# Sample's output product in column pairs, one backward scan per head, and a new order of the opening items

### Which function is being tuned?

```python
def layer(x, pool_hist, n_valid, S0, g_pre_mix, w_in, w_pool, pool_scale, lb, g_hg_norm,
          w_out, g_post_mix, g_pre_ffn, w_gate, w_up, w_down, g_post_ffn):
    h = rmsnorm(x, g_pre_mix)                       # D_MODEL 1024
    u, zq, zf, zi, zg = jnp.split(h @ w_in, 5, axis=-1)   # 512 columns each
    y_pool = pool_mix(u_ext, n_valid, w_pool, pool_scale) # window means over 2, 4, 8, 16 frames
    q = jax.nn.silu(zq)
    fgate = lb + (1.0 - lb) * jax.nn.sigmoid(zf)
    kin = (1.0 - lb) * jax.nn.sigmoid(-zf)
    S1, o = hgrn_run(S0, to_heads(q), to_heads(kin), to_heads(zi), to_heads(jnp.log(fgate)))
    o = rmsnorm(o.transpose(0, 2, 1, 3), g_hg_norm).reshape(B, L, D_HG)
    y_hg = o * jax.nn.silu(zg)
    x = x + rmsnorm(jnp.concatenate([y_pool, y_hg], axis=-1) @ w_out, g_post_mix)
    h2 = rmsnorm(x, g_pre_ffn)
    f = (jax.nn.silu(h2 @ w_gate) * (h2 @ w_up)) @ w_down  # D_FF 2816
    return x + rmsnorm(f, g_post_ffn), new_pool, S1

def hgrn_chunk(S0, q, k, v, logf):     # 4 heads x 128, per 64-frame chunk
    b = jnp.cumsum(logf, axis=2)
    decay = jnp.exp(b[:, :, :, None, :] - b[:, :, None, :, :])  # causal pairs only
    attn = jnp.einsum('bhtk,bhsk,bhtsk->bhts', q, k, decay)
    o = attn @ v + (q * jnp.exp(b)) @ S0
    S1 = jnp.exp(b_last)[..., None] * S0 + (k * jnp.exp(b_last - b)).T @ v
    return S1, o
```

### What does the change do?

Three parts of the code and the order of the opening are changed.

1. `F` of the sample tile: for each of 8 contraction chunks there are now two matmuls of 256 columns, one into partitions 0 to 63 and one into 64 to 127, where there was one of 512 columns into partitions 0 to 63. ScalarE's sum of squares and VectorE's copy out read both halves, and VectorE adds the two sums.
2. `GB` of a head: four backward scans of 64 steps and one of 512, each from its own reset values, become one scan of 512 steps with a reset every 64. `kH` is read from its first halves; these halves are then multiplied by `mid`, the decay of the block between, to give the second factor.
3. `HO`, the store of the prompt's final state, stands behind the last up product and no longer at the end of the list.
4. `START` has a new order. The diff shows only its first and last lines; the items themselves are the same.

```diff
@@ START (the list of items up to the output product of tile 3)
-    ("N1S", 1, 0), ("N1S", 1, 1), ("N1R", 1, 0), ("N1R", 1, 1), ("N1S", 1, 2), ("N1S", 1, 3), ("N1C", 1, 0),
-    ("N1C", 1, 1), ("N1R", 1, 2), ("N1T", 1, 0), ("N1C", 1, 2), ("N1T", 1, 1), ("N1T", 1, 2), ("N1R", 1, 3),
-    ("N1C", 1, 3), ("N1T", 1, 3), ("W", 1, "f", 0), ("W", 1, "f", 1), ("W", 1, "f", 2), ("W", 1, "q", 0),
-    ("GA", 1, 0), ("N1S", 0, 0), ("N1R", 0, 0), ("W", 1, "f", 3), ("N1C", 0, 0), ("GB", 1, 0), ("W", 1, "q", 1),
-    ("GA", 1, 1), ("GB", 1, 1), ("XL", 2), ("W", 1, "q", 2), ("W", 1, "v", 0), ("N1T", 0, 0), ("GA", 1, 2),
-    ("W", 1, "v", 1), ("W", 1, "v", 2), ("W", 1, "g", 0), ("GB", 1, 2), ("W", 1, "g", 1), ("WPT",), ("W", 0, "f", 0),
-    ("W", 1, "q", 3), ("GA", 1, 3), ("GB", 1, 3), ("W", 0, "q", 0), ("W", 0, "q", 1), ("GA", 0, 0), ("W", 1, "v", 3),
-    ("W", 1, "u", 0), ("W", 1, "u", 1), ("A", 1, 0), ("O", 1, 0), ("NK", 1, 0), ("E", 1, 0), ("NK", 1, 1),
...
-    ("G", 2, 19), ("N1R", 4, 3), ("U", 2, 18), ("U", 2, 19), ("G", 2, 20), ("G", 2, 21), ("N1C", 4, 2), ("N1T", 4, 2),
-    ("N1C", 4, 3), ("U", 2, 20), ("N1T", 4, 3), ("Z", 3, 3), ("U", 2, 21), ("FQ", 3, 0),
+    ("N1S", 1, 0), ("N1S", 1, 1), ("N1R", 1, 0), ("N1R", 1, 1), ("XL", 2), ("N1S", 1, 2), ("N1S", 1, 3),
+    ("N1C", 1, 0), ("N1C", 1, 1), ("N1R", 1, 2), ("N1C", 1, 2), ("N1R", 1, 3), ("N1C", 1, 3), ("N1T", 1, 0),
+    ("N1T", 1, 1), ("N1T", 1, 2), ("N1T", 1, 3), ("W", 1, "f", 0), ("W", 1, "f", 1), ("W", 1, "f", 2),
+    ("W", 1, "q", 0), ("GA", 1, 0), ("W", 1, "q", 1), ("GB", 1, 0), ("N1S", 0, 0), ("W", 1, "f", 3), ("N1R", 0, 0),
+    ("N1C", 0, 0), ("W", 1, "v", 0), ("W", 1, "v", 1), ("GA", 1, 1), ("GB", 1, 1), ("W", 1, "q", 2), ("W", 1, "q", 3),
+    ("GA", 1, 2), ("GB", 1, 2), ("W", 1, "v", 2), ("N1T", 0, 0), ("W", 0, "q", 0), ("W", 0, "f", 0), ("W", 1, "v", 3),
+    ("GA", 1, 3), ("GB", 1, 3), ("W", 1, "g", 0), ("W", 1, "g", 1), ("W", 0, "f", 1), ("W", 1, "u", 0), ("GA", 0, 0),
+    ("NK", 1, 0), ("E", 1, 0), ("W", 0, "q", 1), ("W", 1, "u", 1), ("P", 1, 0), ("A", 1, 0), ("W", 1, "u", 2),
...
+    ("N1C", 4, 3), ("N1T", 4, 1), ("N1T", 4, 2), ("Z", 3, 3), ("G", 2, 21), ("U", 2, 20), ("U", 2, 21), ("OY", 3, 3),
+    ("TL", 3, 3), ("FQ", 3, 0), ("N1T", 4, 3),
@@ -299,7 +300,7 @@
     out += second[second.index(("F", 3, 0, 0)):]
     for p in range(3, NT + 1):
         out += cycle(p, NT)
-    out.append(("HO",))
+    out.insert(out.index(("U", NT, NFC - 1)) + 1, ("HO",))
     return place_stores(out, NT)
 
 
@@ -379,7 +380,7 @@
     th = [sb(f"th{i}", [128, TT + 1], F32) for i in range(3)]
     tR = sb("tR", [128, TT], F32)
     tA = sb("tA", [128, TT], F32)
-    tB = sb("tB", [128, TT // 2], F32)
+    mid = sb("mid", [128, 4], F32)
     tE1 = sb("tE1", [128, TT], F32)
     qf_p = sb("qf", [128, 4, TT], BF16)
     nkT_p = sb("nkT", [128, 4, TT], BF16)
@@ -937,6 +938,13 @@
                     q.wait_ge(S["tl_evac"], no("TL", t, j))
                 sv = weights(it).rearrange("p (k n) -> p k n", k=8)
                 take(it)
+                if t == 0:
+                    for kc in range(8):
+                        for c in range(2):
+                            ins = h.matmul(bank(it)[64 * c:64 * c + 64, 0:256], aF_s[:, kc, :], sv[:, kc, 256 * c:256 * c + 256],
+                                           start=(kc == 0), stop=(kc == 7), skip_group_check=True, tile_position=(0, 64 * c))
+                    ins.then_inc(S["f_full"], 1)
+                    continue
                 for kc in range(8):
                     ins = h.matmul(bank(it)[0:P, :], yT_of(t)[:, kc, j * 128:j * 128 + P], sv[:, kc, :],
                                    start=(kc == 0), stop=(kc == 7))
@@ -1107,6 +1115,12 @@
                 q.wait_ge(S["f_full"], no("F", t, j, 1))
                 free_junk(it)
                 b0 = bank_of[("F", t, j, 0)]
+                if t == 0:
+                    h.activation(junk[0:64, 0:512].rearrange("p (a n) -> p a n", a=2), psum[0:64, b0:b0 + 2, 0:256], AF.Square,
+                                 accum_out=stat_of(0)[0:64, 36:37])
+                    h.activation(junk[64:128, 0:512].rearrange("p (a n) -> p a n", a=2), psum[64:128, b0:b0 + 2, 0:256], AF.Square,
+                                 accum_out=stat_of(0)[64:128, 37:38]).then_inc(S["f_sq"], 1)
+                    continue
                 h.activation(junk[0:P, :], psum[0:P, b0:b0 + 2, :].rearrange("p a n -> p (a n)"), AF.Square,
                              accum_out=stat_of(t)[0:P, 36 + j:37 + j]).then_inc(S["f_sq"], 1)
             elif k == "N2S":
@@ -1263,22 +1277,18 @@
                     continue
                 n = tile_gate[(t, hd)]
                 dend = tE1[:, :].rearrange("p (j b t) -> p j b t", j=4, b=4)[:, :, :, CH - 1]
-                last = tA[:, :].rearrange("p (j t) -> p j t", j=4)[:, :, 127]
-                h.reciprocal(last, dend[:, :, 1])
-                h.reciprocal(qtab[:, hd, :, 0:5:4], dend[:, :, 0:3:2]).then_inc(S["gb_end"], 1)
-                q.wait_ge(S["gb_end"], 3 * n - 2)
-                for j in range(4):
-                    lo = 128 * j
-                    ins = h.tensor_tensor_scan(tB[:, 64 * j:64 * j + 64][:, ::-1], f[:, lo + 64:lo:-1], tA[:, lo + 127:lo + 63:-1],
-                                               0.0, ALU.mult, ALU.max)
-                ins.then_inc(S["gb_end"], 1)
-                q.wait_ge(S["gb_end"], 3 * n - 1)
-                h.reciprocal(last, dend[:, :, 3]).then_inc(S["gb_rec"], 1)
+                reset = tA[:, :].rearrange("p (j a t) -> p j a t", j=4, a=2)[:, :, :, 63]
+                h.reciprocal(reset, dend[:, :, 1:4:2])
+                h.reciprocal(qtab[:, hd, :, 0:5:4], dend[:, :, 0:3:2])
+                h.tensor_tensor(mid[:, :], dend[:, :, 1], dend[:, :, 2], ALU.mult).then_inc(S["gb_rec"], 1)
                 q.wait_ge(S["gb_rec"], gn + 1)
                 h.tensor_tensor_scan(tE2[:, ::-1], f[:, TT:0:-1], tA[:, ::-1], 0.0, ALU.mult, ALU.max).then_inc(S["gb_end"], 1)
+                q.wait_ge(S["gb_end"], 2 * n - 1)
+                r3 = tE2[:, :].rearrange("p (j t) -> p j t", j=4)[:, :, 0:64]
                 h.scalar_tensor_tensor(kH[:, 4 * hd:4 * hd + 4, :], f[:, 0:TT].rearrange("p (j t) -> p j t", j=4)[:, :, 0:64],
-                                       1.0, tB[:, :].rearrange("p (j t) -> p j t", j=4), ALU.subtract, ALU.mult)
-                q.wait_ge(S["gb_end"], 3 * n)
+                                       1.0, r3, ALU.subtract, ALU.mult)
+                h.tensor_tensor(r3, r3, mid[:, :].unsqueeze(2).to_broadcast([128, 4, 64]), ALU.mult).then_inc(S["gb_end"], 1)
+                q.wait_ge(S["gb_end"], 2 * n)
                 h.scalar_tensor_tensor(nkT_p[:, hd, :], f[:, 0:TT], 1.0, tE2[:, :], ALU.subtract,
                                        ALU.mult).then_inc(S["gb_nk"], 1)
             elif k == "A":
@@ -1364,6 +1374,16 @@
                 if t <= 1:
                     q.wait_ge(S["st_misc"], 64)
                     q.wait_ge(S["e_pool"], 4)
+                if t == 0:
+                    h.tensor_copy(stat_of(0)[0:64, 38:39], stat_of(0)[64:128, 37:38]).then_inc(S["d_hi"], 1)
+                    q.wait_ge(S["d_hi"], 1)
+                    h.tensor_tensor(stat_of(0)[0:64, 39:40], stat_of(0)[0:64, 36:37], stat_of(0)[0:64, 38:39],
+                                    ALU.add).then_inc(S["d_hi"], 1)
+                    gm = gpm_bc[:, :].rearrange("p (a n) -> p a n", a=2)
+                    h.tensor_tensor(fb[0:64, c0:c0 + 2, 0:256], psum[0:64, b0:b0 + 2, 0:256], gm[0:64, :, 0:256], ALU.mult)
+                    h.tensor_tensor(fb[0:64, c0:c0 + 2, 256:512], psum[64:128, b0:b0 + 2, 0:256], gm[64:128, :, 256:512],
+                                    ALU.mult).then_inc(S["f_evac"], 1)
+                    continue
                 if t == 2 and j == 0:
                     q.wait_ge(S["f_x"], no("FR", 0, 0))
                 if t >= 3 and j < 2:
@@ -1417,7 +1437,7 @@
                     if t == 0:
                         h.tensor_scalar(stat_of(0)[0:64, 52:53], stat_of(0)[64:128, 50:51], stat_of(0)[64:128, 51:52], DEPS,
                                         ALU.add, ALU.add).then_inc(S["d_hi"], 1)
-                        q.wait_ge(S["d_hi"], 1)
+                        q.wait_ge(S["d_hi"], 3)
                     h.tensor_scalar(stat_of(t)[0:P, 56 + j:57 + j], stat_of(t)[0:P, 48 + 2 * j:49 + 2 * j],
                                     stat_of(t)[0:P, 49 + 2 * j:50 + 2 * j], stat_of(0)[0:64, 52:53] if t == 0 else DEPS,
                                     ALU.add, ALU.add).then_inc(S["d_ss"], 1)
@@ -1535,7 +1555,9 @@
             elif k == "FQ":
                 t, j = it[1], it[2]
                 q.wait_ge(S["f_sq"], no(*it))
-                rstd(t, 36 + j, 40 + j, 44 + j, 1, DEPS, S["f_e"], no(*it), S["f_rstd"])
+                if t == 0:
+                    q.wait_ge(S["d_hi"], 2)
```

(3 more changed lines are left out.)

### Where does the old version spend its time?

One profiled execution on the slowest core, in us unless ns is written; L12 is line 12 of the kernel. 1 busy time (PEld: TensorE's weight loads), 2 busy tenths in 40 slices (PEclk: granted clock), 3 DMA queues, 4 the chain that ended last, 5 costly groups with the idle time before them and its releaser, 6 DMA issues.

```text
span 2763.5 us, 43953 instructions; the slowest of 8 cores (2756.9 to 2763.5 us)
## 1 busy us (share of the span) xinstructions
PE 2717.0 (98%) x14156; PEld 1273.8 (46%) x14156; DVE 1490.5 (54%) x2639; ACT 872.1 (32%) x2010; POOL 652.6 (24%) x1160
## 2 busy tenths in 40 slices
PE   6899999999999999999999999999999999999998
PEld 3455444444444444444444444444444444444443
DVE  5564555556564564555556564564555556564422
ACT  4643333233233323323233232323333233232211
POOL 5532212213131221312213131221312212131100
PEclk9999999999999999999999999999999999999999
DMA  9599786666657665676666657565575666656553
GB/s 187 167 227 218 187 252 181 215 177 194 201 158 236 175 216 166 181 230 175 215 178 194 199 159 238 172 217 169 177 235 176 215 175 194 197 162 203 160 189 118
DMA packets 255995, 531.08 MB, mean 192 GB/s; under 512 B 183983, under 2 KB 186893, under 8 KB 208826
## 3 DMA queue, kind: packets, MB, share of 16 engines
q1 hardware_dynamic: 243450, 471.63, 56.3%
q0 software_dynamic: 12320, 56.63, 8.6%
HBM read 453.91 MB, written 59.34 MB: 186 GB/s over the span
## 4 chain that ended last, share of the span: by engine, by line
PE 95%; DMA 2%; issue 1%; ACT 1%; DVE 1%; POOL 0%; DVEq 0%; SPq 0%; POOLq 0%; ACTq 0%
PE psum L956 44%; PE psum L991 21%; PE psum L810 11%; PE psum L941 8%; PE psum L816 8%; DMA ring<-w_in 1%; DMA ring<-w_down 1%; PE psum L898 1%; PE psum L913 1%; PE psum L886 1%; DMA wdn_s<-ring 0%; PE psum L967 0%; DMA early<-xs 0%; PE psum L861 0%; PE psum L863 0%
## 5 line engine op out<-in xcount | busy, mean ns | idle before, releaser
L956 PE MATMUL psum<-actF,ring 128*128 128x512 bf16 x5568 | 1232.3, 379 | 1.0 <-DVE hT L1390 0.8
L956 PEld LDWEIGHTS psum<-actF,ring 128*128 128x128 bf16 x5568 | 536.0, 98 | 618.4 <-issue 1.6
L991 PE MATMUL psum<-ring,hT 128*128 128x512 bf16 x2816 | 633.5, 379 | 1.1 <-DVE fb L1414 1.1
L1390 DVE TENSOR_TENSOR hT<-sgate,psum 128x512 bf16<-128x512 bf16 x352 | 240.9, 685 | 580.7 <-PE psum L956 580.5
L1135 ACT ACTIVATE sgate<-psum 128x512 bf16<-128x512 f32 x352 | 210.2, 597 | 863.4 <-PE psum L956 840.3
L991 PEld LDWEIGHTS psum<-ring,hT 128*128 128x128 bf16 x2816 | 274.9, 98 | 333.6 <-issue 3.4
L1458 POOL TENSOR_SCALAR stat<-stat 128x1 f32<-128x1 f32 (+1 forms) x260 | 74.0, 285 | 1201.6 <-ACT junk L1094 662.2
L810 PE MATMUL psum<-actT,ring 128*128 128x512 bf16 x1472 | 340.6, 382 | 2.7 <-DVE actT L1204 1.5
L816 PE MATMUL psum<-ring,actT 128*128 128x512 bf16 x1024 | 234.8, 379 | 2.4 <-ACT th L1045 2.0
L810 PEld LDWEIGHTS psum<-actT,ring 128*128 128x128 bf16 x1472 | 144.3, 98 | 178.6 <-issue 9.1
L941 PE MATMUL psum<-ring,yT 128*128 128x512 bf16 x960 | 210.3, 379 | 0.0
(11 more groups left out here) (210 smaller groups left out, 2383.4 us busy)
## 6 DMA issues: line engine op xcount, KB each, us to landing
ring<-wgu_s SPq DMA_DIRECT2D x168, 1024.0 KB, 6.8
ring<-win_s SPq DMA_DIRECT2D x70, 1024.0 KB, 5.3
ring<-wdn_s SPq DMA_DIRECT2D x60, 1024.0 KB, 5.7
xb<-x SPq DMA_DIRECT2D x64, 512.0 KB, 10.0
ring<-wout_s SPq DMA_DIRECT2D x30, 1024.0 KB, 6.2
y<-xb POOLq DMA_DIRECT2D x60, 512.0 KB, 7.9
ring<-wdn_s SPq DMA_DIRECT2D x30, 768.0 KB, 4.4
ring<-w_gu POOLq DMA_DIRECT2D x6, 1024.0 KB, 16.8
```

The costliest lines, as they stand in the source:

```text
L956: ins = h.matmul(bank(it)[:, 0:T], sv[:, 0 if k == "G" else 1, kc, lo:lo + 128], actF_of(t)[:, kc, 0:T], start=(kc == 0), stop=(kc == 7))
L991: ins = h.matmul(bank(key)[0:P, :], hT_of(t)[:, fc, j * 128:j * 128 + P], sv[:, f, :], start=(fc == 0), stop=(fc == NFC - 1))
L1390: h.tensor_tensor(hT_of(t)[:, fc, 0:T], sgate[g % 2][:, 0:T], bank(it)[:, 0:T], ALU.mult).then_inc(S["u_hm"], 1)
```

### How fast was the old version?

| what | value |
|---|---|
| time, median of 2 runs | 2763.3 us (2762.93 to 2763.68) |
| the profiled execution's own time | 2765.07 us |
| its span, slowest core | 2763.5 us |
| spans of the eight cores | 2756.9 to 2763.5 us |
| TensorE busy (PE) | 2717.0 us, 98% |
| VectorE busy (DVE) | 1490.5 us, 54% |
| ScalarE busy (ACT) | 872.1 us, 32% |
| GpSimd busy (POOL) | 652.6 us, 24% |
| mean granted TensorE clock, this core | 0.997 |
| chain that ended last | PE 95%, DMA 2%, issue, ACT and DVE 1% each |

### What was expected?

The prediction took TensorE to bound the kernel and summed 2763.3 - 1.4 (sample's output product) - 1.2 (the end) - 3.0 (new order, with the backward scan booked in it) = 2757.7 us, range 2751 to 2764.5.

### Faster or slower?

Change in run time: +0.64%.

| | before | after |
|---|---|---|
| median of all runs | 2765.6 us | 2783.6 us |
| ratio after to before | | 1.0064 (95% interval 1.0044 to 1.0083) |
| span of the profiled run, slowest core | 2763.5 us | 2781.0 us |
| spans of the eight cores | 2756.9 to 2763.5 us | 2766.3 to 2781.0 us |
| TensorE busy, slowest core | 2717.0 us | 2705.1 us |

The kernel became slower by 0.64%, some 18 us, where 5.6 us less was forecast. The ratio leaves out executions in which the cores of one die ran at a lower clock; the medians of the first row don't.

What follows compares the result with a forecast made beforehand.

Steps and rivals of the forecast that it cites:

- sample's output product: Sample tile's output product: 16 matmuls of 512 columns become 32 of 256 in column pairs, 3.8 to 2.4 us, 1.4 us gained.
- the earlier store of the state: At the kernel's end: with the state's store gone ahead, the last two row stores leave sooner, 1.2 us gained.
- the new order of the opening: Opening, 20 to 160 us: TensorE idles 16 us and loses about 3 us by its clock; 3 us gain booked, wide uncertainty.
- The way to the other side: Opening: transposes and gate results asked earlier than ScalarE delivers, new stalls of 8 us, reduced clock; about 2769 us, 0.2% slower.
- The backward scan: Per head, 1.9 us of scans go, a multiply of at most 0.58 us comes; VectorE loses about 85 us, mostly slack.
- That nothing of the middle would move: Middle stretch: TensorE busy 500.00 of 500.00 us and a steady tile's item order unchanged, so nothing there can move.

### Why was the prediction wrong?

The forecast was 2757.7 us, from three gains: 1.4 us from sample's output product, 1.2 us from the earlier store of the state, 3 us from the new order of the opening. The measured median was 2783.6 us, ratio 1.0064.

**The step that failed is the new order, booked as a gain of 3 us.** The order alone, put into the kernel before, made it slower by a ratio of 1.0089 (1.0055 to 1.0123), 20 us by the medians and 25 us by the ratio. The rest of the change without the order gave 0.9987 (0.9973 to 1.0001), some 4 us less. So the new order is the main cause of the loss. The forecast had read 16 us of TensorE's idle time and 3 us of clock in the opening as a stock from which a new order could only draw. But idle time of the old order says nothing about what the new one does. A reader of the order has to ask, for each moved item, what stands behind it in each engine's queue.

It lost the time in four places, three large ones and a small one. Each is an engine that works its list in turn and stood at one item while the item that TensorE needed was further back:

1. Sample's copy out of PSUM stood behind the backward scan of tile 2's first head. VectorE after the change, slowest core:

```profile
139.68 1.28 DVE L1400 SCALAR_TENSOR_TENSOR xb<-fb,stat,xb 128x1024 f32<-128x1024 f32 x1 [2.75 <-POOL stat L1480]
140.88 0.20 DVE L1281 RECIPROCAL tA<-tE 128x8 f32<-128x8 f32 x1
...
141.29 1.23 DVE L1285 TENSOR_TENSOR_SCAN fb<-th,tA 128x512 f32<-128x512 f32 x1
142.62 1.01 DVE L1288 SCALAR_TENSOR_TENSOR kH<-th,fb 128x256 bf16<-128x256 f32 x1
143.56 0.83 DVE L1290 TENSOR_TENSOR fb<-fb,mid 128x256 f32<-128x256 f32 x1
144.51 0.69 DVE L1292 SCALAR_TENSOR_TENSOR nkT<-th,fb 128x512 bf16<-128x512 f32 x1
...
146.25 0.69 DVE L1384 TENSOR_TENSOR fb<-psum,gpm_bc 64x512 f32<-64x512 f32 x1
```

   VectorE first waits 2.75 us for GpSimd, then runs 4.3 us of the scan's chain, and frees the banks at 146.9 us. TensorE's next input projection of tile 2 waited 5.8 us for them. The scan stood ahead of that copy in the old order too, but there the rows' product before it had waited 0.17 us only, the chain began at 135.1 us, and the copy was done by 143.5 us, with no wait of TensorE behind it. The kernel before, slowest core:

```profile
133.87 1.28 DVE L1380 SCALAR_TENSOR_TENSOR xb<-fb,stat,xb 128x1024 f32<-128x1024 f32 x1 [0.17 <-DVE fb L1371]
135.07 0.17 DVE L1267 RECIPROCAL tA<-tE 128x4 f32<-128x4 f32 x1
...
142.30 1.22 DVE L1371 TENSOR_TENSOR fb<-psum,gpm_bc 64x1024 f32<-64x1024 f32 x1 [1.25 <-ACT junk L1110]
```

   With the scan moved behind the copy the wait was 1.2 to 1.4 us, and a new one of 2.0 us came right behind it: the stretch from tile 1's output product to its first gate product fell from 47.0 to 45.8 us.

2. The casts of gate and up blocks 3 and 5, which GpSimd issues from memory to the scratch copy, were issued 8 and 12 us later (130.5 and 155.8 us, where it was 122.5 and 144.0). The cast of block 5, before and after, slowest core of each:

```profile
144.03 0.59 POOL L1490 DMA_DIRECT2D wgu_s<-w_gu  x1
155.80 0.54 POOL L1510 DMA_DIRECT2D wgu_s<-w_gu  x1
```

   SyncE can load a block back only when its cast has landed: at 164.7 us before, and the load was issued at 164.7; at 183.1 us after, and the load was issued at 184.7. By then it stood behind the load of tile 3's rows as well. The chain of waits after the change, slowest core, goes by these rows:

```profile
139.61 14.57 DMA xb<-w_gu
...
154.23 27.60 DMA wgu_s<-xb
...
184.66 22.68 DMA ring<-wgu_s
...
207.59 1.86 PE psum L975 x32
```

   It runs from the cast load of block 0 over its store, which frees the room for tile 3's rows, to block 5's load, which lands at 207.3 us. Five cores of eight waited 6.9 to 8.1 us for it; on them the stretch from tile 1's first gate product to tile 3's output product took 8 to 12.5 us longer than the 270.4 us of before, on the other three 0.5 to 2.2 us, and 1.7 us of that is work that the new order moved into it. Moving only the row load behind the block's load did not help: the block was then issued at 181.2 us, when its cast had landed, and ScalarE and with it TensorE waited for the rows instead. With the other moves made and the two casts back at 125 and 142 us as well, the stretch fell from 277.1 to 272.0 us, which is the 270.4 of before and the moved work: the late casts were most of that stretch's loss.

3. The scaling of tile 4's last quarter stood ahead of the transposing load of its second. Both need one of two buffers, so VectorE waited. After the change, slowest core, VectorE and TensorE:

```profile
442.20 1.28 DVE L1205 SCALAR_TENSOR_TENSOR xn<-xb,stat,early 128x1024 bf16<-128x1024 f32 x1 [6.03 <-DMA actT<-xn]
443.40 1.12 DVE L1330 SCALAR_TENSOR_TENSOR S<-S,carry,psum 128x128 f32<-128x128 f32 x4
...
445.63 1.12 DVE L1362 SCALAR_TENSOR_TENSOR yhg<-psum,stat,sgg 128x128 bf16<-128x128 f32 x4
...
446.89 1.44 PE L949 MATMUL psum<-ring,yT 128*128 128x512 bf16 x3 [4.68 <-DVE yhg L1362]
```

   VectorE was idle 6.03 us for the transposing load; the product that frees the bank of tile 3's second output product came three items of VectorE later, and TensorE waited 4.7 us. Moving that one load forward took the stretch from tile 3's to tile 4's output product from 172.9 us (median of the cores) to 166.4 us on every core (165.9 before).

4. The small one is near 48 us. Sample's transposed rows are copied out of PSUM by VectorE, and the new order has the backward scan of tile 1's third head ahead of that copy. After the change, slowest core:

```profile
44.31 0.40 PE L799 MATMUL psum<-ident,xn 64*128 64x64 bf16 x8
45.68 1.61 DVE L1292 SCALAR_TENSOR_TENSOR nkT<-th,fb 128x512 bf16<-128x512 f32 x1
47.22 0.68 DVE L1218 TENSOR_TENSOR hT<-psum,cst 128x512 bf16<-128x512 bf16 x1
48.15 0.80 PE L811 MATMUL psum<-hT,ring 128*128 128x64 bf16 x16 [3.43 <-DVE hT L1218]
```

   TensorE waited 3.1 to 3.4 us on all cores, and 4.4 to 4.6 us where the order was changed alone. This is read from the traces; no run moved it back.

With the scan behind the copy, the row load four items back and the transposing load forward, the ratio fell from 1.0064 to 1.0013 (1.0001 to 1.0025), and with the two casts earlier as well to 1.0006 (0.9995 to 1.0017).

**The clock made each wait dearer.** At each of the three large waits the granted clock fell to half, within the wait or at its end, and stayed there for 2.9 to 5.2 us behind it. After the change, slowest core, around them:

```profile
144.00:152.00 8.00, 4.53 (x14) 1.88 (x16) 7.54 (x11) 2.74 (x4) 2.12 (x6) 0.57 1.04 162
205.00:213.00 8.00, 5.19 (x48) 3.67 (x50) 0.29 (x1) 0.28 (x1) 0.00 (x0) 0.57 0.99 366
444.00:452.00 8.00, 4.88 (x13) 1.95 (x15) 2.91 (x10) 1.11 (x2) 0.11 (x1) 0.57 0.55 113
```

The same 8 us stretches of the kernel before all stood at 1.00. Between 30 and 460 us a core ran 8.5 us at half clock before and 23.9 us after (medians). That is 15.4 us more, and at half speed at most 7.7 us of the 15.1 us that the median core lost. The larger part is the waits themselves: TensorE's gaps of over 0.3 us in that time, summed over a core (medians), went from 15.8 to 30.3 us. The two overlap, since some of the half-clock time lies within the waits, and what the rest of the change gained goes off their sum. The Trainium skill, "TensorE: Matmul & The Clock Gate", in the part on the HAM clock gate, has the granted clock at one of two levels, 1.2 or 2.4 GHz, and falling when TensorE is idle. The traces agree: full or half, nothing between, and half after each of these waits.

**The way to the other side was named, but too small and at another engine.** The prediction's strongest counter-case was stalls from the reordered opening and a stretch at the lower clock, some 11 us over the forecast, to 2769 us. It had the kind of mechanism, and blamed ScalarE. The queues that stood still were VectorE's and, for the loads, those of GpSimd and SyncE, and the kernel became 18 us slower than before, where the counter-case had 6.

**Sample's output product: right.** Forecast 1.4 us from two matmuls of 256 columns side by side in place of one of 512; with the old order kept, the stretch from tile 1's output product to its first gate product, which holds the product, fell from 42.3 to 40.9 us.

**The earlier store of the state: right in kind, too small.** Forecast 1.2 us, measured 2.3 us (8.1 to 5.8 us from the last matmul to the end). The issue of the last stores came 1.7 us sooner relative to the last matmul; the other 0.6 us is in their landing, 2.0 us after the issue instead of 2.6.

**The backward scan: right that it buys no time, wrong in size.** The forecast took 1.3 us off VectorE per head, 85 us in all. Busy time fell by 31.8 us, 0.5 us per head. The new multiply was put at no more than 0.58 us, like the kH product, and took 0.98; the kH product itself went from 0.58 to 1.08 us. Its duration, set against GpSimd's two-input products in the same traces, points to why. Before, 34 of 64 had GpSimd mostly silent and took 0.40 us on average, and 30 beside it took 0.77. After, 59 of 64 ran beside it at 1.13 us and 5 alone at 0.43. GpSimd's qf product, released by the same signal, went from 1.06 to 1.51 us. The change had moved that signal from ahead of the short scans to just ahead of the long one, so that both engines now work side by side. This comparison is within the traces and was not tried apart. The Trainium skill, "GPSIMD Engine Reference", key points, says that GpSimd shares its SBUF interfaces with VectorE and contends with instructions that have two SBUF inputs, which agrees. None of it cost time in the middle: from tile 4 to the last matmul both kernels take 2161 us.

**That nothing of the middle would move: right.** From tile 4's output product to the last matmul it was 2161.4 us before and 2161.2 after.

**What stays open.** Three cores keep a wait of 2.5 to 4.6 us near 219 us even with the casts early. With the casts early, what the new order still costs lies ahead of tile 1's first gate product, 2.0 us up to tile 1's output product and 2.5 us from there, counted at equal work, beside the waits of 3.1 to 3.4 us near 48 us and 2.0 us near 148 us; no run takes either away, so whether the new order can be mended into a gain is not shown.

### What carries over to other kernels?

Where one list orders all engines, a changed order is not priced by the old idle time but item by item: for every item that TensorE needs next, ask what stands ahead of it in the queue of the engine that releases it, and whether that can itself wait. The same two items can stand one ahead of the other at no cost in one list and at 5 us in another: the scan stood ahead of sample's copy before too, but was done sooner. A load that goes through a chain (cast to memory, load again) must be judged by the issue of its first link; moving the last link's place in the queue gained nothing here. And when stretches of two orders are compared, count the work in each: three groups of matmuls that changed their stretch made a loss of 1.6 us look like a gain of 1.9. A wait costs more than its length: here 2.9 to 5.2 us at half clock, so up to 2.6 us more, came behind waits of 4.7 to 8.1 us.

### What did the runs show of the hardware?

- Around waits of 4.7 to 7.2 us the granted clock averaged 0.57 over 8 us, where the same stretches stood at 1.00 without the wait. Over the opening, half-clock time was 8.5 us a core with the old order (with old and new code alike), 27.3 us with the new order alone, and 13.7 us with new order and new code once the scan, the row load and the transposing load had been moved.
- A VectorE product of 128x256 elements with two fp32 inputs took 0.40 to 0.43 us alone, and beside GpSimd's two-input products 0.77 us on average before and 1.13 us after the change; GpSimd's qf product went from 1.06 to 1.51 us on average.
- Cores with the same program took two paths: after the change five cores waited 6.9 to 8.1 us for a block and three at most 1.0 us. The slowest core sets the time, so a load that comes late on one core is already a loss.
